# GpSimd takes six of the 31 filter taps of every channel chunk in a depthwise convolution

## What was changed

GpSimd gets six taps of each chunk, those that follow PE's. It scales the first into `cacc2` and each later one into `tap`, and adds that to `cacc2`: 12 scalings and 10 additions of 128x256 for a pair, each ordered behind what it needs by a semaphore. `cacc2` has two halves, which alternate by pair. PE has two taps less of each chunk, VectorE four less. VectorE adds `cacc2` to `cacc` before it adds PE's bank.

```diff
-PE_TAPS = (4, 6, 10, 12)
+PE_TAPS = (2, 4, 8, 10)
+POOL_TAPS = 6
...
+        cacc2 = view(2 * max(PE_TAPS) * P + KD, 2, 2, T, of=HIGH)
+        tap = view(2 * max(PE_TAPS) * P + KD + 4 * T, 2, T, of=HIGH)
...
+            def taps(i):
+
+                g, first = nc.gpsimd, PE_TAPS[i]
+                acc = cacc2[:, i % 2]
+                pool.wait_ge(glu_ready, 2 * i + 2)
+                if i >= 2:
+                    pool.wait_ge(conv_ready, i - 1)
+                n = 2 * POOL_TAPS * i
+                for m in range(POOL_TAPS):
+                    j = first + m
+                    for a in range(2):
+                        c = 2 * i + a
+                        if m >= 1:
+                            pool.wait_ge(tap_added, n + 2 * (m - 1) + a + 1)
+                        dst = tap[:, a, :] if m else acc[:, a, :]
+                        ins = g.tensor_scalar(dst, upad[:, c, j:j + T], vcol("dw_w", c * TAPS + j), None, ALU.mult)
+                        ins.then_inc(tap_scaled if m else tap_added, 1)
+                    for a in range(2):
+                        if m:
+                            pool.wait_ge(tap_scaled, 2 * (POOL_TAPS - 1) * i + 2 * (m - 1) + a + 1)
+                            g.tensor_tensor(acc[:, a, :], acc[:, a, :], tap[:, a, :], ALU.add).then_inc(tap_added, 1)
+
+            for i in range(4):
+                taps(i)
...
                 for c in cs:
-                    j = PE_TAPS[i]
+                    j = PE_TAPS[i] + POOL_TAPS
                     tick(v.tensor_scalar(cacc[:, c, :], upad[:, c, j:j + T], vcol("dw_w", c * TAPS + j),
                                          vcol("dw_b", c), ALU.mult, ALU.add))
-                for j in range(PE_TAPS[i] + 1, TAPS):
+                for j in range(PE_TAPS[i] + POOL_TAPS + 1, TAPS):
                     for c in cs:
                         dve.wait_ge(dve_seq, seq[0] - 1)
                         tick(v.scalar_tensor_tensor(out=cacc[:, c, :], in0=upad[:, c, j:j + T],
...
                 ks = slice(2 * i, 2 * i + 2)
+                dve.wait_ge(tap_added, 2 * POOL_TAPS * (i + 1))
+                step(v.tensor_tensor(cacc[:, ks, :], cacc[:, ks, :], cacc2[:, i % 2], ALU.add))
                 v.tensor_tensor(cacc[:, ks, :], cacc[:, ks, :],
                                 PS[:, CONV_BANKS[i], :].rearrange("p (a t) -> p a t", t=T),
                                 ALU.add).then_inc(conv_ready, 1)
```

More of the change, by code:

```diff
@@ L252, in build @@
         sc_zero, sel_ready, pad_zero = sems("sc_zero sel_ready pad_zero")
+        tap_scaled, tap_added = sems("tap_scaled tap_added")
         silu_c, ada_done, ada_rows, ada_turned, ada_stored, mods_ready = sems(
```

## The program it belongs to

```python
def conformer_conv_mixer(h, pw1_w, pw1_b, dw_w, dw_b, ln_g, ln_b, pw2_w, pw2_b):
    u = h @ pw1_w + pw1_b
    u = u[..., :CONV_DIM] * jax.nn.sigmoid(u[..., CONV_DIM:])
    u = lax.conv_general_dilated(
        u, dw_w[:, None, :], window_strides=(1,), padding=[(CONV_WIDTH - 1, 0)],
        dimension_numbers=('NWC', 'WIO', 'NWC'), feature_group_count=CONV_DIM) + dw_b
    u = jax.nn.silu(layer_norm(u, ln_g, ln_b))
    return u @ pw2_w + pw2_b
# D_MODEL = CONV_DIM = 1024, SEQ = 256, CONV_WIDTH = 31, all float32; 16 experts, top 2
# x = x + gate1 * mixer(h); then x = x + gate2 * moe_ffn(...)
```

## The kernel as it stood

| | before |
|---|---|
| median of 3 runs | 907.38 us |
| time of the profiled execution | 904.27 us |
| its span in the trace | 902.2 us |
| PE, matmuls | 761.2 us busy, 84% |
| DVE (VectorE) | 290.4 us busy, 32% |
| ACT (ScalarE) | 202.8 us busy, 22% |
| POOL (GpSimd) | 1.5 us busy, 10 instructions |
| granted PE clock over the span | 0.942 of full |

### Profiler output for the unedited kernel

The page is one execution under the profiler, slowest core; times in us unless marked ns, Lnnn a source line. Parts: engine busy times, 40 slices in busy tenths (PEclk is TensorE's granted clock), DMA queues, the critical chain, the costliest instruction groups (busy, mean ns, idle before and its releaser), DMA issues.

```text
span 902.2 us, 24821 instructions
## 1 busy us (share of the span) xinstructions
PE 761.2 (84%) x11021; PEld 572.5 (63%) x11021; DVE 290.4 (32%) x823; ACT 202.8 (22%) x366; POOL 1.5 (0%) x10
## 2 busy tenths in 40 slices
PE   3799999999597998667997999989668898789674
PEld 2486665676375766545775788858456687667553
DVE  0303121712631221101224399861552122112112
ACT  2214211422331112011222312340531121211100
POOL 0000000000000000000000000000000000000000
PEclk9899989999799999879999999999879999999978
DMA  9999757417969999999999685442219996999996
GB/s 354 379 394 336 265 212 274 158 37 311 398 247 419 421 419 420 420 421 417 421 385 364 208 294 186 187 173 108 93 48 420 421 417 283 369 416 424 416 422 243
DMA packets 70666, 284.18 MB, mean 315 GB/s; under 512 B 3520, under 2 KB 11840, under 8 KB 62016
## 3 DMA queue, kind: packets, MB, share of 16 engines
q1 hardware_dynamic: 70592, 283.05, 79.7%
HBM read 281.99 MB, written 1.05 MB: 314 GB/s over the span
## 4 chain that ended last, share of the span: by engine, by line
PE 65%; DMA 16%; DVE 8%; issue 4%; SPq 3%; ACT 2%; DVEq 0%; ACTq 0%
PE ps L829 15%; DMA ring<-w_down 8%; PE ps L845 8%; DMA ring<-w_gate 7%; PE ps L701 6%; PE ps L628 6%; PE ps L810 5%; PE ps L541 4%; PE ps L435 4%; PE ps L478 3%; SPq L402 3%; PE ps L838 2%; DMA ring<-ada_w 2%; DVE work L1261 2%; PE ps L682 1%
## 5 line engine op out<-in xcount | busy, mean ns | idle before, releaser
L829 PE MATMUL ps<-ring,work 128*32 128x128 f32 x4992 | 162.1, 286 | 43.5 <-DMA ring<-w_gate 18.0
L829 PEld LDWEIGHTS ps<-ring,work 128*32 128x32 f32 x4992 | 148.5, 115 | 58.7 <-issue 39.2
L1043 ACT ACTIVATE work<-ps 128x128 f32<-128x128 f32 x47 | 13.1, 278 | 364.2 <-PE ps L829 364.2
L1448 DVE TENSOR_TENSOR work<-ps,work 128x128 f32<-128x128 f32 x47 | 13.7, 291 | 224.9 <-PE ps L829 224.9
L810 PE MATMUL ps<-work 32*128 32x256 f32 x816 | 63.6, 418 | 9.6 <-issue 7.0
L1261 DVE SCALAR_TENSOR_TENSOR work<-work,vecs 128x256 f32<-128x256 f32 x176 | 70.0, 475 | 0.0
L845 PE MATMUL ps<-ring,work 128*32 128x256 f32 x992 | 62.9, 390 | 4.9 <-DMA ring<-w_down 3.9
L701 PE MATMUL ps<-hT,ring 128*128 128x256 f32 x256 | 58.0, 389 | 3.9 <-ACT hT L889 3.9
L1043 ACT ACT_TABLE_LOAD x47 | 60.3, 1283 | 1.2 <-issue 0.3
L701 PEld LDWEIGHTS ps<-hT,ring 128*128 128x128 f32 x256 | 49.3, 195 | 13.9 <-issue 6.8
L810 PEld LDWEIGHTS ps<-work 32*128 32x128 f32 x816 | 39.7, 193 | 26.3 <-issue 22.9
(11 more groups left out here) (251 smaller groups left out, 825.8 us busy)
## 6 DMA issues: line engine op xcount, KB each, us to landing
ring<-w_gate SPq DMA_DIRECT2D x32, 2048.0 KB, 24.2
ring<-ada_w SPq DMA_DIRECT2D x24, 2048.0 KB, 11.6
ring<-w_up SPq DMA_DIRECT2D x22, 2048.0 KB, 25.0
ring<-w_down SPq DMA_DIRECT2D x22, 2048.0 KB, 25.6
expert_slots<-w_up SPq DMA_DIRECT2D x10, 2048.0 KB, 28.2
expert_slots<-w_down SPq DMA_DIRECT2D x10, 2048.0 KB, 28.9
ring<-pw SPq DMA_DIRECT2D x8, 1024.0 KB, 13.9
ring<-w_uq SPq DMA_DIRECT2D x3, 1536.0 KB, 8.0
```

Of the source, the lines that this page charges most:

```text
L829: ins = mm(PS[BLK * q:BLK * q + BLK, i, 0:P], hgb[:, k, :], w[:, k, q * P:(q + 1) * P], start=(k == 0), stop=(k == KD - 1))
L1043: A(sg, PS[:, 0, 0:P], ACT.Silu).then_inc(silu_done[l], 1)
```

## Timing with the edit

New time over old: 1.0225, so slower.

The changed kernel takes 928.49 us, median of 4 runs (924.0 to 930.42), against 907.38 us, median of 4 too (907.01 to 908.11): 1.0225 times the time of before, with a 95% interval of 1.0187 to 1.0262, so about 21 us slower. The profiled execution took 928.39 us and spans 926.6 us at a granted PE clock of 0.917.

What follows compares the result with a forecast made beforehand. The prediction took the convolution stage to become VectorE's sum, held up by GpSimd: 12.7 us less, 2.6 more, 2 of idle time gone, 40 more, so 28 us longer. 907.4 + 28 gives 935 us, between 913 and 952.

Steps and rivals of the forecast that it cites:

- The mechanism: Convolution stage: VectorE's two-SBUF-input taps and GpSimd's instructions wait for each other, each of 88 stopping VectorE about 0.45 us, together 40 us.
- a stage 28 us longer: Convolution stage as VectorE's sum: 12.7 us less, 2.6 more, 2 of idle time gone, 40 more.
- the other terms: VectorE in the convolution stage: 32 taps fewer, 12.7 us less; four additions, 2.6 us more; 2 us of idle time gone.
- the step that GpSimd alone would keep up with VectorE: Convolution stage: GpSimd's scalings and additions, estimated at 11 to 12 us a pair, would alone keep pace with VectorE.
- VectorE's sum: Convolution stage becomes VectorE's total work: 12.7 us less, 2.6 more, 2 of idle time gone, 40 more.
- What follows: Behind the convolution stage: fed by an already full ring of weights, it only moves later.
- The way to the other side: Convolution stage: engines barely disturb each other, last pair starts 4.5 us sooner, ends some 6 us earlier; faster by over 0.2%: 0.20.

## Afterwards

### Why the prediction held, and where its terms were off

The forecast was 935 us, in a range of 913 to 952, for a measured 928.5 us. The stage below is the stretch from VectorE's first gating to its last addition; it took 81.3 us before and 97.7 us after. The mechanism was right; that the two numbers lie so close is partly luck, since the stage was put 11.6 us too long and what follows it too short.

- **The cause was right and is shown.** I had taken it that a VectorE tap, which reads two SBUF tensors, and an instruction of GpSimd hold each other up. The main cause of the 21 us is this: GpSimd's 88 instructions stretch VectorE's taps, 144 of them from 57.3 us (at the old 0.398 us each) to 83.2 us. With the same 88 instructions put beside the old kernel, their sums unused, 176 taps went from 70.0 to 98.2 us and the time from 908.5 to 935.7 us. With GpSimd only writing to SBUF beside the old kernel, the same taps took 70.0 us. With the partial sums in PSUM, so that a tap reads one SBUF tensor, the whole change took 905.9 us. The Trainium skill (SBUF — State Buffer, "SBUF: two separate sides") gives the pair of ports that the two engines share as an exclusive lock, taken by a VectorE operation with two SBUF inputs only against a GpSimd operation that reads SBUF. The runs agree with that: GpSimd's reading instructions stretched the taps and its memsets did not.
- **How much each GpSimd instruction costs was put too high.** I took 0.45 us for each, 40 us together; measured are 25.9 us / 88 = 0.29 us in the change and 0.32 us beside the old kernel. The 0.45 us was about right for an addition, which stretches one VectorE tap from 0.47 to 0.94 us. It was wrong for a scaling, which stretches one to 0.69 us and so costs 0.21 us. That is about half of an addition's 0.87 us and a fifth of a scaling's 1.07 us. An addition reads two SBUF tensors and a scaling one, which fits the ratio; why it is so is not shown. The Trainium skill (SBUF — State Buffer, "SBUF: two separate sides") says that the engine that comes second "fully blocks" for the whole instruction of the other. The taps lost only a part of GpSimd's recorded length, and the measurement decides. This step takes 14 us off the forecast of a stage 28 us longer; the other terms gave 2.4 us back, and 16.4 us were measured.
- **GpSimd's own length was put too low.** I had stretched a memset and a 32-column addition to 0.4 us for a scaling and 0.6 to 0.7 us for an addition, 11 to 12 us for a pair. They took 1.07 and 0.87 us, 21 us for a pair, and 0.93 and 0.73 us, 18 us for a pair, beside taps that read PSUM. With too low a length and too high a share of it, two errors partly cancelled. So the step that GpSimd alone would keep up with VectorE failed as well: in the last pair VectorE waited 1.6 us for it in the change.
- **VectorE's sum** was right in kind. Taps 83.2 for 70.0 us, so 13.2 more; four additions 3.3 us (2.6 forecast); first taps 0.4 us more, idle time 0.7 us less: 16.2 of the 16.4 us. I had 2 us of idle time gone: the wait of 2.3 us for ScalarE did go, but one of 1.6 us for GpSimd's last sum came.
- **What follows did not only move later.** PE had gaps while VectorE ran on, its granted clock was 0.79 to 0.80 in the second half of the stage, and the stretch between the stage and the router took 2.3 us more. The profiled executions lie 24.4 us apart: 16.4 us in the stage, 2.3 us behind it and 7.0 us in the last expert layer (267.9 against 260.9 us), less 1.3 us by which the stage began sooner. In that layer the same 4559 matmuls kept PE busy for 214.5 us at a granted clock of 0.87, against 206.3 us at 0.91. In three other kernels whose expert layer is the same (GpSimd's work beside the old kernel, memsets beside it, partial sums in PSUM) it took 262.2 to 265.3 us at 0.92 to 0.89. By the medians the whole difference is 21.1 us. How much of the 7.0 us belongs to the change, and why the clock was lower there, stays open.
- **The way to the other side**, 901.5 us if the engines barely disturbed each other, would have fallen short too. With the partial sums in PSUM the disturbance of the taps was gone. The last pair then did start 4.9 us sooner after the stage's beginning (4.5 us forecast). The time was still 905.9 us, within the noise of before, because GpSimd's 18 us for the last pair outlast VectorE's work and the last addition waits 4.7 us for them.

### What to carry to other kernels

Before work goes to GpSimd beside a busy VectorE, look at how many SBUF tensors VectorE's instructions read: here a helper's 88 instructions took 26 us from VectorE and spared it 12.7 us of taps. Where they read two SBUF tensors, VectorE's partial sums can be kept in PSUM: with that alone the changed kernel went from 928.5 to 905.9 us, though not below the kernel before. A shadow run, the helper's work beside the unchanged kernel with nobody using it, prices this in one go. Then compare the helper's time for the last portion with the main engine's, since that portion is waited for even when the rest overlaps.

### What the runs showed of the hardware that I had not expected

- A GpSimd instruction that reads SBUF stretches one VectorE tap with two SBUF inputs: an addition of 128x256 by 0.47 us, a scaling by 0.21 us. The taps between run at their old 0.47 us.
- GpSimd scales 128x256 float32 from SBUF with a column of factors in 0.93 us, longer than it adds two such tensors (0.73 us), both without VectorE's two-input taps beside them; with them it is 1.07 and 0.87 us, so the hold-up goes both ways.
- A VectorE tap that takes its second input from PSUM and writes there took 484 ns against 475 ns with SBUF alone; moving the accumulator cost next to nothing.
- GpSimd's memsets left VectorE's two-input taps at 474 ns, but stretched its one-input scaling from SBUF to SBUF from 410 ns to a mean of 1038 ns, one memset of 128x1024 lasting 956 ns. Beside GpSimd's reading instructions the same scaling took 460 ns on the mean: 412 to 415 ns for the first of each pair, which started ahead of GpSimd, and 485 to 565 ns for the second, which ran beside GpSimd's first scaling.
